# Router of a mixture-of-experts layer: logits taken from scaled rows, the shift added as one row

**Profiler page.** The page is one execution under the profiler, slowest core; times in us unless marked ns, Lnnn a source line. Parts: engine busy times, 40 slices in busy tenths (PEclk is TensorE's granted clock), DMA queues, the critical chain, the costliest instruction groups (busy, mean ns, idle before and its releaser), DMA issues. The chain is left out here.

```text
span 1242.1 us, 18911 instructions
## 1 busy us (share of the span) xinstructions
PE 1146.6 (92%) x7709; PEld 944.6 (76%) x7710; DVE 729.7 (59%) x1084; ACT 505.2 (41%) x850; POOL 108.1 (9%) x123
## 2 busy tenths in 40 slices
PE   7998999999899999999999998999999999797666
PEld 5886799999799879999978776888887766454333
DVE  3477777787866677787786323546456543323223
ACT  3567544344445554344445222345543422212111
POOL 5000000100000000100000000000000022222220
PEclk9999999999999999999999977899999889999888
DMA  9952478777473337877846321355645748999995
GB/s 275 285 171 68 136 241 300 270 282 271 165 245 124 103 113 246 316 274 277 290 138 151 111 61 67 112 184 184 207 151 220 306 198 363 415 371 414 422 422 231
DMA packets 120740, 285.02 MB, mean 229 GB/s; under 512 B 11581, under 2 KB 72250, under 8 KB 108000
## 3 DMA queue, kind: packets, MB, share of 16 engines
q1 hardware_dynamic: 110608, 248.77, 56.1%
q0 software_dynamic: 10064, 35.32, 8.8%
HBM read 281.87 MB, written 2.20 MB: 229 GB/s over the span
## 5 line engine op out<-in xcount | busy, mean ns | idle before, releaser
L1853 DVE TENSOR_TENSOR w_lo<-ring,w_hi 128x1024 fp32r<-128x1024 f32 (+1 forms) x272 | 319.5, 1211 | 96.8 <-ACT w_hi L1400 86.6
L1400 ACT ACTIVATE w_hi<-ring 128x1024 fp32r<-128x1024 f32 (+1 forms) x272 | 277.8, 1051 | 151.0 <-PE acc L648 132.8
L646 PE MATMUL pp<-x_hi,w_hi 128*128 128x256 f32 x896 | 259.9, 290 | 3.7 <-DVE x_lo L1838 2.1
L647 PE MATMUL pp<-x_lo,w_hi 128*128 128x256 f32 x896 | 255.9, 286 | 0.0
L648 PE MATMUL pp<-x_hi,w_lo 128*128 128x256 f32 x896 | 255.7, 285 | 0.0
L646 PEld LDWEIGHTS pp<-x_hi,w_hi 128*128 128x128 f32 x896 | 174.3, 195 | 12.8 <-issue 7.7
L647 PEld LDWEIGHTS pp<-x_lo,w_hi 128*128 128x128 f32 x896 | 174.4, 195 | 1.4 <-issue 0.2
L648 PEld LDWEIGHTS pp<-x_hi,w_lo 128*128 128x128 f32 x896 | 174.2, 194 | 0.0
L646 PE MATMUL acc<-w_hi,x_hi 128*128 128x512 f32 (+2 forms) x320 | 127.9, 400 | 5.3 <-DVE x_lo L1838 4.1
L647 PE MATMUL acc<-w_lo,x_hi 128*128 128x512 f32 (+2 forms) x320 | 123.0, 384 | 0.0
L648 PE MATMUL acc<-w_hi,x_lo 128*128 128x512 f32 (+2 forms) x320 | 122.9, 384 | 0.0
(11 more groups left out here) (367 smaller groups left out, 1813.0 us busy)
## 6 DMA issues: line engine op xcount, KB each, us to landing
ring<-in_w_up_dram SPq DMA_DIRECT2D x32, 1024.0 KB, 5.4
ring<-in_w_down_dram SPq DMA_DIRECT2D x32, 1024.0 KB, 6.8
exp_ring<-in_w_dram SPq DMA_DIRECT2D x32, 1024.0 KB, 17.5
stage<-in_w_ada_dram POOLq DMA_DIRECT2D x48, 512.0 KB, 6.4
ring<-in_w_in_dram SPq DMA_DIRECT2D x24, 1024.0 KB, 5.2
big<-in_w_dram SPq DMA_DIRECT2D x24, 1024.0 KB, 14.6
mod<-in_w_dram SPq DMA_DIRECT2D x16, 1024.0 KB, 15.2
ring<-in_w_in_a_dram SPq DMA_DIRECT2D x12, 1024.0 KB, 14.3
```

The costliest lines, as they stand in the source:

```text
L646: pe.matmul(out, lhs[0], rhs[0], start=start, stop=False)
L647: pe.matmul(out, lhs[0], rhs[1], start=False, stop=False)
L1400: act.activation(shaped(high_half(b, k), raw), raw, ACT.Copy).then_inc(S["hi_ready"], 1)
L1853: dve.tensor_tensor(shaped(low_half(b, k), raw), raw, shaped(high_half(b, k), raw), ALU.subtract).then_inc(S["lo_ready"], 1)
```

**Timings so far.**

| | us |
|---|---|
| median of three runs | 1239.55 (1239.36 to 1239.57) |
| profiled execution, its own time | 1244.12 |
| span of the profiled execution | 1242.1 |
| granted TensorE clock, mean share of full speed | 0.957 |
| PE busy | 1146.6 (92%) |
| DVE busy | 729.7 (59%) |
| ACT busy | 505.2 (41%) |

**Reference program.**

```python
def rmsnorm(x, g):
    xf = x.astype(jnp.float32)
    y = xf * lax.rsqrt(jnp.mean(xf * xf, axis=-1, keepdims=True) + EPS)
    return (y * g.astype(jnp.float32)).astype(x.dtype)

def modulate(x, shift, scale):
    return x * (1.0 + scale) + shift

def hier_moe(u, w_grp, b_grp, w_exp, b_exp, w1, w3, w2):   # u = modulate(rmsnorm(x, g), shift, scale)
    ...
    grp_logits = (t @ w_grp).astype(jnp.float32) + b_grp.astype(jnp.float32)
    grp_prob = jax.nn.softmax(grp_logits, axis=-1)
    _, g_sel = lax.top_k(grp_logits, 1)
    ...
    exp_logits = ((t @ w_exp).astype(jnp.float32) + b_exp.astype(jnp.float32)).reshape(n_tok, N_GROUPS, EXPERTS_PER_GROUP)
    ...
    for gi in range(N_GROUPS):
        hid = jax.nn.silu(jnp.einsum('td,edf->tef', t, w1[gi])) * jnp.einsum('td,edf->tef', t, w3[gi])
        hid = hid * gate[:, gi, :, None].astype(hid.dtype)
        out = out + jnp.einsum('tef,efd->td', hid, w2[gi])
    return out.reshape(b, s, d)
```

**Change tried.** The logits no longer wait for the root mean square. PE turns the rows as soon as they are scaled (`m_ready`), and the logits of the rows without it are multiplied by it, row by row, when the vector engine reads them. What shift and bias give to the logits is the same for all tokens: PE turns the shift into columns (`shift_columns`), multiplies it with the router's weights (`shift_row`), and spreads the row over all partitions (`every_row`); ScalarE copies between these. The vector engine writes the modulated rows in the gather's order itself, and ScalarE's `router_rows` is gone. `busy` issues products of constants into an unused bank: two ahead of the wait for the mask, one ahead of the first gather. Two tables are computed ahead of the residual, and two weight loads wait for the logits too.

```diff
--- before.py
+++ after.py
@@ -241,6 +241,7 @@
         lg_experts, first_at, second_at, ordered, rest = (carve(1, 8, 8) for _ in range(5))
         best1, top_at, best2, gap, ratio, first_gate, second_gate = (carve(1, 8) for _ in range(7))
         group_ordered, group_one, group_exp = (carve(1, QT, 4) for _ in range(3))
+        lg_shift = carve(1, 36)
         group_top, group_at, group_sum = (carve(1, QT) for _ in range(3))
         gates, picked, posn = (carve(1, QT, EXPERTS) for _ in range(3))
         w_rt = carve(1, KT, 36)
@@ -302,7 +303,7 @@
             lat_copied lat_stat lat_rstd lat_done rq_done rk_done uqr_in ukv_in ukv_used kpe_done uq_ready uq_done pe_done vmla_done
             rv_done sret_ready st_ready y_ready y_done hn_stat hn_rstd rg_done gr_done yret_ready ret_merged gm_done
             mla_taken mla_merged wo_done out_stored out_ready
-            r_stat r_rstd rows_ready r_row0 r_out res_ready sq2_done u_ready u_done lg_ready lg_copied lg_max lg_exp lg_m2 lg_e2 mask_ready pos_ready trips_ready
+            r_stat r_rstd rows_ready r_row0 r_out res_ready m_ready sq2_done u_done cols_mm cols_done crow_mm crow_done lg_ready lg_copied lg_max lg_exp lg_m2 lg_e2 mask_ready pos_ready trips_ready
             sel_ready gsel_ready xe_ready xe_done w1_full w1_moved w1_used w3_used w2_used w3_full w2_full silu_done hid_done turn_ready turned_done y0_ready y0_scaled y1_scaled y0_done y1_done y0_low y1_low
             sums_ready final_chain
             """.split()}
@@ -467,6 +468,7 @@
             for e in range(4):
                 load_w1(1, e)
             sp.wait_ge(S["u_done"], QT)
+            sp.wait_ge(S["lg_ready"], 1)
             load_w2(0, 3)
             load_w2(0, 2)
 
@@ -1214,18 +1216,41 @@
 
             def turn_rows(q):
 
-                pe.wait_ge(S["u_ready"], q + 1)
+                pe.wait_ge(S["m_ready"], q + 1)
                 tile_to_feature_major(o_tm, q)
                 return groups[0]
 
-            def logits(q, turned_at):
+            def logits(q, turned_at, between=lambda: None):
 
                 for kt in range(KT):
                     if kt % 4 == 0:
                         emptied(turned_at - 2 + kt // 4)
-                    pe.matmul(pp[:, q, 0:36], q_t[:, kt, q * 128:(q + 1) * 128], w_rt[:, kt, :],
-                              start=(kt == 0), stop=False)
-                return pe.matmul(pp[:, q, 0:36], con("ones", 1), brow[0:1, 0:36], start=False, stop=True)
+                    if kt == 4:
+                        between()
+                    last = pe.matmul(pp[:, q, 0:36], q_t[:, kt, q * 128:(q + 1) * 128], w_rt[:, kt, :],
+                                     start=(kt == 0), stop=(kt == KT - 1))
+                return last
+
+            def shift_columns():
+
+                for k in range(KT):
+                    last = pe.matmul(acc[:, 0, k:k + 1], mod[0:1, 3072 + 128 * k:3200 + 128 * k],
+                                     con("ones", 1)[:, 0:1], start=True, stop=True)
+                last.then_inc(S["cols_mm"], 1)
+
+            def shift_row():
+
+                pe.wait_ge(S["cols_done"], 1)
+                for k in range(KT):
+                    pe.matmul(acc[0:1, 1, 0:36], modc[:, 0, k:k + 1], w_rt[:, k, :], start=(k == 0), stop=False)
+                pe.matmul(acc[0:1, 1, 0:36], con("ones", 1)[:, 0:1], brow[0:1, 0:36], start=False, stop=True)\
+                    .then_inc(S["crow_mm"], 1)
+
+            def every_row():
+
+                pe.wait_ge(S["crow_done"], 1)
+                pe.matmul(pp[:, 0, 64:100], con("ones", 1), brow[0:1, 0:36], start=True, stop=True)\
+                    .then_inc(S["crow_mm"], 1)
 
             def residual_in(q):
 
@@ -1233,10 +1258,14 @@
                     pe.matmul(acc[:, 2 * q + half, :], ident, h_tm[:, q, 512 * half:512 * half + 512],
                               start=True, stop=False)
 
-            for q in range(QT):
-                last = logits(q, turn_rows(q))
-            last.then_inc(S["lg_ready"], 1)
+            tile0 = turn_rows(0)
+            shift_columns()
+            logits(0, tile0)
+            tile1 = turn_rows(1)
+            shift_row()
+            logits(1, tile1, every_row).then_inc(S["lg_ready"], 1)
             residual_in(0)
+            busy(2, tp[:, 0, :])
 
             pe.wait_ge(S["mask_ready"], 1)
             pe.matmul(pp[:, 0, 0:32], con("tri"), picked[:, 0, :], start=True, stop=True)
@@ -1254,6 +1283,7 @@
                                          start=(q == 0), stop=(q == 1))
                 last.then_inc(S["xe_ready"], 1)
 
+            busy(1, tp[:, 0, :])
             pe.wait_ge(S["u_done"], QT)
             pe.wait_ge(S["sel_ready"], 1)
             gather(0)
@@ -1727,11 +1757,6 @@
                 act.wait_ge(S["r_stat"], 2 + q + 1)
                 act.activation(rstd[:, q:q + 1], sr[:, q:q + 1], ACT.Sqrt).then_inc(S["r_rstd"], 1)
 
-            def router_rows(q):
-                act.wait_ge(S["u_ready"], q + 1)
-                act.activation(u_tm[:, q, :].rearrange("p (k j) -> p j k", k=KT),
-                               o_tm[:, q, :].rearrange("p (j k) -> p j k", k=KT), ACT.Copy).then_inc(S["u_done"], 1)
-
             def router_turned(q):
                 for half in range(2):
                     copied([q_t[:, 4 * half:4 * half + 4, q * 128:(q + 1) * 128]])
@@ -1740,11 +1765,15 @@
             router_squares(0)
             router_root(0)
             router_turned(0)
+            act.wait_ge(S["cols_mm"], 1)
+            act.activation(modc[:, 0, :], acc[:, 0, 0:8], ACT.Copy).then_inc(S["cols_done"], 1)
             router_squares(1)
             router_root(1)
-            router_rows(0)
             router_turned(1)
-            router_rows(1)
+            act.wait_ge(S["crow_mm"], 1)
+            act.activation(brow[0:1, 0:36], acc[0:1, 1, 0:36], ACT.Copy).then_inc(S["crow_done"], 1)
+            act.wait_ge(S["crow_mm"], 2)
+            act.activation(lg_shift, pp[:, 0, 64:100], ACT.Copy).then_inc(S["crow_done"], 1)
 
             act.wait_ge(S["lg_max"], 1)
             for q in range(QT):
@@ -2372,12 +2401,15 @@
 
             def scale(q):
                 dve.wait_ge(S["res_ready"], q + 1)
-                link(dve.tensor_tensor(o_tm[:, q, :], h_tm[:, q, :], mod[:, 4096:5120], ALU.mult))
+                dve.tensor_tensor(o_tm[:, q, :], h_tm[:, q, :], mod[:, 4096:5120], ALU.mult).then_inc(S["m_ready"], 1)
 
             def shift(q):
+                by_row, by_tile = "p (j k) -> p j k", "p (k j) -> p j k"
+                dve.wait_ge(S["m_ready"], q + 1)
                 dve.wait_ge(S["r_rstd"], 2 + q + 1)
-                dve.scalar_tensor_tensor(o_tm[:, q, :], o_tm[:, q, :], rstd[:, q:q + 1], mod[:, 3072:4096],
-                                         ALU.mult, ALU.add).then_inc(S["u_ready"], 1)
+                dve.scalar_tensor_tensor(u_tm[:, q, :].rearrange(by_tile, k=KT), o_tm[:, q, :].rearrange(by_row, k=KT),
+                                         rstd[:, q:q + 1], mod[:, 3072:4096].rearrange(by_row, k=KT),
+                                         ALU.mult, ALU.add).then_inc(S["u_done"], 1)
 
             def router_stat(q):
                 at = slice(6 + q, 7 + q)
@@ -2385,27 +2417,31 @@
                 link(dve.tensor_scalar(sv[:, at], sv[:, at], 1.0 / D, EPS, ALU.mult, ALU.add))
                 dve.reciprocal(sr[:, q:q + 1], sv[:, at]).then_inc(S["r_stat"], 1)
 
-            dve.wait_ge(S["tile_ready"], 1)
-            residual(0)
-            scale(0)
             quads, rounds = (con("iota")[:, 0:n] for n in (QUADS, ROUNDS))
             link(dve.tensor_scalar(limits, rounds, float(SLOTS), None, ALU.mult))
             link(dve.tensor_tensor(upto, quads.unsqueeze(2).to_broadcast([128, QUADS, QUADS]),
                                    quads.unsqueeze(1).to_broadcast([128, QUADS, QUADS]), ALU.is_ge))
+            dve.wait_ge(S["tile_ready"], 1)
+            residual(0)
+            scale(0)
             router_stat(0)
             dve.wait_ge(S["tile_ready"], 2)
             link(residual_half(1, 0))
-            shift(0)
             used(B_WO + 3)
             residual_half(1, 1).then_inc(S["res_ready"], 1)
             scale(1)
             router_stat(1)
+            shift(0)
             shift(1)
 
             dve.wait_ge(S["lg_ready"], 1)
+            dve.wait_ge(S["crow_done"], 2)
             for q in range(QT):
-                dve.tensor_copy(lg_groups[:, q, :], pp[:, q, 0:4])
-            link(dve.tensor_copy(lg_experts[:, :, :].rearrange("p (q g) e -> p q (g e)", q=QT), pp[:, :, 4:36]))
+                dve.scalar_tensor_tensor(lg_groups[:, q, :], pp[:, q, 0:4], rstd[:, q:q + 1], lg_shift[:, 0:4],
+                                         ALU.mult, ALU.add)
+                last = dve.scalar_tensor_tensor(lg_experts[:, 4 * q:4 * q + 4, :].rearrange("p g e -> p (g e)"),
+                                                pp[:, q, 4:36], rstd[:, q:q + 1], lg_shift[:, 4:36], ALU.mult, ALU.add)
```

(1 more changed line is left out.)

**Forecast.** The prediction took the router as one chain of PE and vector engine in turns, then 1 MB transfers setting the pace. Its terms, with some luck in the clock, summed to -3 us: 1236.5 us, range 1233.5 to 1240.8.

**Effect.** The kernel needs nearly the same time, 0.33% less.

| | us |
|---|---|
| before, median of 20 runs in pairs with the change | 1240.33 (1237.73 to 1247.83) |
| with the change, median of 20 runs | 1237.20 (1230.24 to 1243.01) |
| ratio | 0.9967, 95% interval 0.9952 to 0.9981 |

What follows compares the result with a forecast made beforehand.

Steps and rivals of the forecast that it cites:

- some luck: Across the router: how long the clock holds, counted in to reach the likeliest sum of -3 us; full clock throughout about 1234.5.
- The router's gain reaches the end one for one: After the second four experts' weights load at 1015.94 us, 1 MB transfers set the pace, passing on any router gain or loss.
- The pause goes: -1.9 us: Before tile 0 is turned: PE's 1.95 us pause disappears, as scaled rows are there when output products end; -1.9 us.
- The added passes cost 3.7 us at full clock, 6.9 at half: On PE: about 32 added passes, less old bias products, cost 3.7 us at full clock, at most 6.9 at half.
- The clock holds for tile 0 and part of the rest, and once down does not come back through thin work; the logits come at about the old time, 0 to -0.5 us: At the logits: about 2 us back from the clock, added passes near 4 us, so 0 to -0.5 us.
- Reading the logits with two operands: +0.3 us: After the logits' products: reading them with two operands adds 0.3 us.
- The constant products fill the pause before the gather, which runs at full clock: -1.8 us: Before the gather: constant products fill PE's pause, so its 32 passes take 3.6 us instead of 5.44; -1.8 us.
- The way to slower: the clock halves and the added passes cost their full price: Clock halves at 985.3, added passes cost up to 6.9 us, constant products delay counts: +3, 1242.5 us; slower 0.16.

**Why the prediction was right in its number, and where a step missed.**

Forecast were 1236.5 us, 3 us less than before; measured were 1237.2 us, by the ratio 0.33% less, 4.1 us, so the direction and the size hold. Part of that is luck: the forecast's own terms were 0 to -0.5 us for the logits, +0.3 for reading them and -1.8 for the gather, in all -1.5 to -2.0, and the rest of the 3 us was put down to "some luck" in how long the clock holds.

The main cause of the gain: with rows turned before the root mean square is applied, PE no longer stands idle for 1.95 us ahead of tile 0, and so keeps full clock for much of the logits. With that pause alone put back into the new kernel, the stage (from the router's first vector instruction to the load of the next four experts' weights) grew by 5.3 us and the kernel took 1.0010 of the time before in place of 0.9967; with the same pause filled by products of constants it was back at 0.9967. The intervals of these two, 0.9998 to 1.0022 and 0.9955 to 0.9978, lie apart. Filling alone was not enough: the old kernel with its pause ahead of tile 0 filled, and the late constant products added, had a stage of 38.58 us in place of 35.18, as PE then stood idle for 1.23 us ahead of tile 1 and ran tile 1's logits at half clock. Its ratio was 0.9988 (0.9975 to 1.0002), an interval that just overlaps that of the change.

The second cause is the constant products behind the logits, which let the gather run at full clock: without them the gather took 5.36 us in place of 3.81, the stage 0.96 us more, and the ratio was 0.9987. Its interval (0.9972 to 1.0003) overlaps that of the change, so their worth in the whole time is not settled.

Point by point:

- *The router's gain reaches the end one for one.* It held. The stage shrank by 4.27 us, and the rest took 221.73 us before and 221.72 after. In the profiles of the other kernels the rest scattered, from 221.6 to 222.4 us and once 223.33, so one profile shows this no closer than to a microsecond.
- *The pause goes: -1.9 us.* It held: tile 0 was turned 2.27 us earlier. Of the 0.3 beyond the pause about half is there because the turning now follows the last output product without a gap; the other half is the start of the measure, which came 0.17 us later against PE's output products than before.
- *The added passes cost 3.7 us at full clock, 6.9 at half.* It was too high. The product itself gives less, 32 x 0.11 = 3.5 us at full clock. And the passes were sized by passes with 128 columns of weights. The shift's columns indeed took 1.87 us for 16 passes at full clock (0.117 each), but the sixteen passes of the shift row, whose weights are one column, took 0.89 us, partly at half clock, and 0.62 in the run where they were wholly at full clock (0.039 each); the two that spread the row took 0.34. With 0.15 for the bias all added passes took 3.25 us, and 1.14 us of old bias products went: net 2.1. The Trainium skill, page "TensorE: Matmul & The Clock Gate", section "LDWEIGHTS (loading the stationary operand)", says that loading weights takes time by their columns and not by their rows; the trace agrees: at full clock a pass with weights of 1 row and 128 columns took 0.117 us, one with 128 rows and 1 column 0.039, although the first multiplied 1 column and the second 36.
- *The clock holds for tile 0 and part of the rest, and once down does not come back through thin work; the logits come at about the old time, 0 to -0.5 us.* This step missed, and it is the term that was mis-sized. The logits were done 3.20 us earlier (15.49 against 18.69): 2.27 from the earlier start, 2.1 lost to the added passes, and 3.0 won on the old passes and the waits between them, where the forecast had about 2 for the clock and near 4 for the added passes. The clock fell at about 983.7, in the middle of tile 0's logits, but came back at about 987, and all of tile 1's logits ran at full clock; before the change it had stayed down through 10 us of the same kind of work, until behind the wide residual products. With the pause put back it also came back during thin work, near 989.7. In a run without the constant products, and in the one with the pause filled, it did not fall under the logits at all. The prediction took a long low stretch behind a pause as the way of thin products as such; the filled pause shows that what stood ahead of them matters as much. A pause is not the only way to a fall, though: in the profile of the change PE had none ahead of 983.7, and with the shift's columns turned twice, again without a pause, the clock was at half from about 984.7 to 1001.7.
- *Reading the logits with two operands: +0.3 us.* It held, but the constant products added nearly as much again, which the sum had left out. The counts of chosen experts on PE started 4.85 us after the first reading in place of 4.28. The mask itself took 0.30 us longer (4.53 from the first reading to its end, against 4.23); the rest is the constant products, which had lost time to half clock and were not yet through.
- *The constant products fill the pause before the gather, which runs at full clock: -1.8 us.* It held: 5.44 to 3.81 us, and 1.63 us less in the stretch to the first expert products.
- *The way to slower: the clock halves and the added passes cost their full price.* Forecast were +3 us. It did not come. With the pause put back the stage was 1.03 us longer than before the change, and the kernel was at 1.0010, within an interval across 1, so no run shows the kernel clearly slower than before.

The vector engine's permuted rows and ScalarE's freed copy play no part in these profiles: the two slower writes (1.99 us each against 1.30) end 2.18 us before the vector engine can read the logits, and 0.58 us before in the run with the pause filled; ScalarE had waited 1.03 us for PE ahead of tile 1's copy already before the change. Not tried was the change with `router_rows` kept on ScalarE, nor a new order of the vector engine's work alone. In the old kernel the root for tile 0 was there at 981.32, while the shift began at 982.44, behind two tables and half of the other tile's residual; by an estimate from these two times, putting it first would have shortened the pause by up to 1.1 us. What stays open is what decides whether the clock falls under the logits, and how often it does: each kernel was profiled once, and two profiles of the same chain differed by 1.48 us there.

**What to carry to other kernels.**

Where thin products follow a pause, price the pause by what the clock does behind it, not by its length: here 2 us of idleness cost 5 us, and the same 2 us filled with wide products of constants cost nothing that the times show. That is one kernel, and the clock was also seen to fall with no pause ahead. Algebra that lets PE start before a statistic is known was worth most here where it closed such a pause; and filler is worth putting in only where PE is ahead, since behind a chain at half clock it stood in the way of the next step and gave back most of its gain (ratio 0.9992, with an interval across 1). Size added passes by the columns of their weights: 0.117 us for 128 columns and 0.039 for one, at full clock.

**What the runs showed of the hardware.**

- Before the change PE was busy almost without a gap from 986 to 995, at passes of 36 columns and short transposes, with the granted clock at 0.50 (1.2 GHz) throughout; in the run with the pause filled it was busy with the same kind of passes for 8.7 us, 979.10 to 987.84, at 1.00 (2.4 GHz). Being busy alone did not set the level.
- With no pause of PE ahead, the clock still fell to 0.50 in the middle of thin products, at about 983.7 with the change and at about 984.7 with the shift's columns turned twice; with the same products up to the logits and no constant products behind them, it stayed at 1.00 until PE stood idle behind the residual products.
- Writing its result with a step of 128 elements, its operands read in order, a vector instruction over 128x1024 fp32 took 1.99 us in place of 1.30. A ScalarE copy of that size, read and written in the same way, had taken 1.98, beside 1.06 for a contiguous square.
